# Differential attention: the u units in front of the second pair of q/k units, and the Fourier transforms spread over the heads

**Profiler page.** The page is one execution under the profiler, slowest core; times in us unless marked ns, Lnnn a source line. Parts: engine busy times, 40 slices in busy tenths (PEclk is TensorE's granted clock), DMA queues, the critical chain, the costliest instruction groups (busy, mean ns, idle before and its releaser), DMA issues.

```text
span 1024.2 us, 13567 instructions
## 1 busy us (share of the span) xinstructions
PE 971.4 (95%) x5056; PEld 798.9 (78%) x5056; DVE 613.6 (60%) x1029; ACT 478.0 (47%) x753; POOL 135.6 (13%) x112
## 2 busy tenths in 40 slices
PE   8999999998999897998999999998898999999995
PEld 5999678686878775876778888876887778888884
DVE  3787777566474656676565454447575656454544
ACT  5665555544485543474244434343466235343330
POOL 5633874100100001001000000001000110000001
PEclk9999999999999899999999999999999999999998
DMA  8644222345343214532246555543523226555521
GB/s 325 228 169 155 93 78 83 123 164 197 133 137 111 83 42 174 206 124 83 83 164 246 168 202 175 199 161 133 206 91 116 83 83 230 187 194 190 185 83 42
DMA packets 21947, 151.78 MB, mean 148 GB/s; under 512 B 2560, under 2 KB 2944, under 8 KB 3968
## 3 DMA queue, kind: packets, MB, share of 16 engines
q1 hardware_dynamic: 19872, 142.62, 39.1%
q10 hardware_dynamic: 2016, 8.34, 2.2%
HBM read 149.90 MB, written 1.05 MB: 147 GB/s over the span
## 4 chain that ended last, share of the span: by engine, by line
PE 81%; DVE 9%; ACT 5%; issue 2%; DMA 1%; POOL 1%; SPq 0%; POOLq 0%; DVEq 0%; ACTq 0%
PE ps L469 16%; PE ps L475 16%; PE ps L471 16%; PE ps L1009 4%; PE ps L498 3%; PE ps L500 3%; PE ps L502 3%; PE ps L536 2%; PE ps L518 2%; DVE wlo L1615 2%; ACT whi L1181 2%; PE ps L1026 1%; PE ps L632 1%; PE ps L1070 1%; PE ps L635 1%
## 5 line engine op out<-in xcount | busy, mean ns | idle before, releaser
L1181 ACT CAST whi<-raw 128x2048 fp32r<-128x2048 f32 x134 | 255.5, 1911 | 176.6 <-PE ps L475 145.8
L1615 DVE TENSOR_TENSOR wlo<-raw,whi 128x1024 fp32r<-128x1024 f32 x134 | 172.9, 1290 | 164.1 <-ACT whi L1181 163.8
L469 PE MATMUL ps<-whi,ahi 128*128 128x512 f32 (+1 forms) x480 | 188.9, 393 | 4.8 <-DVE alo L2050 4.8
L471 PE MATMUL ps<-wlo,ahi 128*128 128x512 f32 (+1 forms) x480 | 186.9, 389 | 0.0
L475 PE MATMUL ps<-whi,alo 128*128 128x512 f32 (+1 forms) x480 | 181.8, 390 | 0.0
L1621 DVE TENSOR_TENSOR wlo<-raw,whi 128x1024 fp32r<-128x1024 f32 x112 | 136.4, 1218 | 0.0
L469 PE MATMUL ps<-whi,bhi 128*128 128x512 f32 (+1 forms) x302 | 118.5, 393 | 6.4 <-DVE blo L1632 2.9
L471 PE MATMUL ps<-wlo,bhi 128*128 128x512 f32 (+1 forms) x302 | 116.0, 384 | 0.0
L469 PEld LDWEIGHTS ps<-whi,ahi 128*128 128x128 f32 x480 | 90.9, 189 | 26.2 <-DVE alo L2050 7.9
L475 PEld LDWEIGHTS ps<-whi,alo 128*128 128x128 f32 x480 | 90.7, 189 | 18.5
L471 PEld LDWEIGHTS ps<-wlo,ahi 128*128 128x128 f32 x480 | 90.9, 189 | 18.0
(11 more groups left out here) (273 smaller groups left out, 1550.0 us busy)
## 6 DMA issues: line engine op xcount, KB each, us to landing
raw<-in_wstream SPq DMA_DIRECT2D x134, 1024.0 KB, 4.8
par<-in_params ACTq DMA_DIRECT2D x5, 1024.0 KB, 6.8
tab<-in_tables ACTq DMA_DIRECT2D x1, 1354.0 KB, 7.7
res<-in_x SPq DMA_DIRECT2D x2, 512.0 KB, 4.6
out<-res SPq DMA_DIRECT2D x2, 512.0 KB, 2.6
par<-in_params ACTq DMA_DIRECT2D x1, 512.0 KB, 9.2
arena<-in_wf ACTq DMA_DIRECT2D x2, 256.0 KB, 5.9
arena<-in_wsmall ACTq DMA_DIRECT2D x1, 256.0 KB, 8.2
```

Source lines behind the costliest of these rows:

```text
L469: pe.matmul(banks[b][:, 0:cw], h_, wh[:, i, c], start=st, stop=False, skip_group_check=True)
L471: pe.matmul(banks[b][:, 0:cw], h_, wl[:, i, c], start=False, stop=False, skip_group_check=True)
L1181: act.copy(whi[:, u % SPL, :], raw[:, u % RAW, :]).then_inc(w_hi, 1)
L1615: dve.tensor_tensor(wlo[:, u % SPL, c], raw[:, u % RAW, c], whi[:, u % SPL, c].bitcast(F32), ALU.subtract).then_inc(w_lo_v, 1)
```

**Starting point.**

| | before |
|---|---|
| time, median of 3 runs | 1026.09 us (1021.88 to 1029.63) |
| the profiled execution's own time | 1026.04 us |
| its span | 1024.2 us |
| mean granted TensorE clock | 0.984 of full speed |
| TensorE (PE) busy | 971.4 us, 95% |
| VectorE (DVE) busy | 613.6 us, 60% |
| ScalarE (ACT) busy | 478.0 us, 47% |
| the chain that ended last | TensorE 81%, VectorE 9%, ScalarE 5% |

**Reference program.**

```python
def second_block(x, ...):
    h = layer_norm(x, ln_in_g, ln_in_b)
    for l in range(DEPTH):                       # DEPTH = 2
        proj = jnp.einsum('bsd,de->bse', h, w_in[l])        # 1024 -> q 512, k 512, v 512, u 512
        ...
        a = diff_attention(q, k, v, lam, lam_init, subln_g[l])
        f = fourier_mix(u, w_f[l], b_f[l])
        mix = jnp.einsum('bse,ed->bsd', jnp.concatenate([a, f], axis=-1), w_o[l])
        h = layer_norm(ALPHA * h + mix, ln1_g[l], ln1_b[l])
        h = layer_norm(ALPHA * h + swiglu(h, w_gu[l], w_down[l]), ln2_g[l], ln2_b[l])

def diff_attention(q, k, v, lam, lam_init, subln_g):        # per head
    s = q_c @ k_c.T * scale - slope * dist                  # c = 0, 1
    p = softmax(s);  o = (p[0] - lam * p[1]) @ v
    o = o * rsqrt(mean(o * o) + eps) * subln_g * (1 - lam_init)

def fourier_mix(u, w_f, b_f):                               # per group g
    f = fft(fft(u_g, axis=features), axis=rows).real
    y_g = f @ w_f[g] + b_f
```

**Change tried.** The order of the weight units becomes `vu` 0 and 1, `qk` 0 and 2, `vu` 2 and 3, `qk` 1 and 3. The 48 pieces follow that order: the 16 of u first (8 before the first head's step, 8 in it), then 16 for each q/k unit in the steps of the second and third heads. The Fourier steps are spread over the steps of heads 2 to 7, at most one of each kind in a head; before, they stood in steps 6 to 9. The points at which ScalarE and VectorE split the next unit move accordingly, with no units ahead of the named one.

```diff
-        plan += [("vu", l, 0), ("vu", l, 1)] + [("qk", l, i) for i in QK_ORDER]
-        plan += [("vu", l, 2), ("vu", l, 3)]
+        plan += [("vu", l, 0), ("vu", l, 1), ("qk", l, 0), ("qk", l, 2)]
+        plan += [("vu", l, 2), ("vu", l, 3), ("qk", l, 1), ("qk", l, 3)]
...
-D_SPLITS = {0: ("qk", 1), 1: ("qk", 3), 2: ("vu", 2), 4: ("vu", 3), 6: ("w_o", 2)}
+D_SPLITS = {0: ("qk", 3), 1: ("w_o", 2), 3: ("w_o", 3), 5: ("w_o", 0), 6: ("w_o", 1)}
 def side_pieces(h):
-    return (0, 12, 22, 32, 36, 40, 44)[h + 2] if h < 5 else 48
+    return (0, 8, 16, 32)[h + 2] if h < 2 else 48
 def fourier_steps(h):
-    return {6: [("pq", 0), ("f", 0)], 7: [("pq", 1), ("fy", 0), ("f", 1)],
-            8: [("pq", 2), ("fy", 1), ("f", 2)],
-            9: [("pq", 3), ("fy", 2), ("f", 3), ("fy", 3)]}.get(h, [])
+    return {2: [("pq", 0)], 3: [("f", 0), ("pq", 1)], 4: [("fy", 0), ("f", 1), ("pq", 2)],
+            5: [("fy", 1), ("f", 2), ("pq", 3)], 6: [("fy", 2), ("f", 3)], 7: [("fy", 3)]}.get(h, [])
...
 # TensorE, side_piece(n): n < 16 are now the u pieces, the rest the q/k pieces
-                            pe.wait_ge(qk_done, 4 * l + 3 + t)      # u into bank G[t]
+                            pe.wait_ge(qk_done, 4 * l + 1 + t)
-                            pe.wait_ge(qk_done, 4 * l + i + 1)      # q/k into bank G[i]
+                            pe.wait_ge(u_done, T * l + i + 1)
 def o_banks():
-                    pe.wait_ge(u_done, T * (l + 1))
+                    pe.wait_ge(qk_done, 4 * (l + 1))
                     pe.wait_ge(do_ss, T * (l + 1))
...
 # ScalarE
-                split.until(("qk", l, 0))
-                qk_out(0)
-                split.until(("qk", l, 2))
-                qk_out(2)
+                split.until(("qk", l, 2), 0)
+                qk_out(0)
+                split.until(("qk", l, 0))
+                qk_out(2)
+                split.until(("qk", l, 1), 0)
...
                     if h == 0:
-                        qk_out(1)
-                    if h == 1:
-                        qk_out(3)
-                    if h == 5:
                         made(act, ("vu", l, 3))
                         for t in range(T):
                             act.copy(u2[:, t, :], G[t]).then_inc(u_done, 1)
+                    if h == 1:
+                        qk_out(1)
+                    if h == 2:
+                        qk_out(3)
                     if h in D_SPLITS:
-                        split.until((D_SPLITS[h][0], l, D_SPLITS[h][1]))
+                        split.until((D_SPLITS[h][0], l, D_SPLITS[h][1]), 0)
 # VectorE
-                for i in QK_ORDER[:2]:
-                    split.until(("qk", l, i))
+                split.until(("qk", l, 0))
+                split.until(("qk", l, 1), 0)
...
-                        split.until((D_SPLITS[h - 1][0], l, D_SPLITS[h - 1][1]))
+                        split.until((D_SPLITS[h - 1][0], l, D_SPLITS[h - 1][1]), 0)
...
                     dve.tensor_reduce(oss[:, NH * t:NH * t + NH], ...).then_inc(do_ss, 1)
-                    fourier_lo(2 + t)
```

More of the change, by code:

```diff
@@ L984, in side_piece @@
                 def side_piece(n):
[L987 to L990, removed]
-                            pe.wait_ge(qk_done, 4 * l + i + 1)
[L992 to L998, removed]
+                    if n < 16:
+                        i, t, k = n // 8, n // 4 % 2, n % 4
                         name, o = ("vu", l, 2 + i), G[t]
                         if i == 0 and k == 0:
-                            pe.wait_ge(qk_done, 4 * l + 3 + t)
+                            pe.wait_ge(qk_done, 4 * l + 1 + t)
                         s = unit_ready(name)
@@ L1007, in side_piece @@
                                  (alo[:, 4 * i + k, tt], whi[:, s, cc]))
+                    else:
+                        i, c, k = n // 16 - 1, n // 8 % 2, n % 8
+                        name, o = ("qk", l, (1, 3)[i]), G[i][:, c * S:(c + 1) * S]
+                        if n % 16 == 0:
+                            pe.wait_ge(u_done, T * l + i + 1)
+                        s = unit_ready(name)
+                        cc = slice(k * S + c * P, k * S + (c + 1) * P)
+                        first, last, done = k == 0, k == KT - 1, n % 16 == 15
+                        steps = ((whi[:, s, cc], ahi[:, k, :]), (whi[:, s, cc], alo[:, k, :]),
+                                 (wlo[:, s, cc], ahi[:, k, :]))
                     for j, (a, b) in enumerate(steps):
```

**Effect.** Change in run time: +3.0%.

The changed kernel takes 1056.95 us (median of 4 runs, 1056.08 to 1057.85); the kernel before, run beside it, 1026.19 us. The ratio is 1.0302 (95% interval 1.0262 to 1.0342): slower by 30.8 us. The profiled execution has a span of 1054.9 us, 30.7 us above the one before, and a mean granted TensorE clock (the share of full speed that the chip let TensorE run at) of 0.968, where it was 0.984.

What follows compares the result with a forecast made beforehand. The prediction took TensorE, busy 95% of the span, as the bound. Per layer 4.4 + 5.5 + 2 + 2.5 - 3.7 = 10.7 us, about 21 us in all, taken as 18, gave 1044 us, range 1031 to 1056.

Steps and rivals of the forecast that it cites:

- What goes: Waits of the packed transforms for ScalarE's copies vanish: 4.9 + 1.3 + 1.1 = 7.3 us over both layers.
- The tail: Attention's end, before the output projection: TensorE idle through six VectorE operations of 0.69 us, about 4.4 us a layer.
- The heads: From the fifth head on, TensorE waits for a shared PSUM bank: 5 to 6 us a layer, 2 at the last head.
- the third fill of a head: From the fifth head on, it needs the Fourier output's bank: some 2.8 us, with about 1.6 us of TensorE work.
- The last head's wait: At the last head, whose combination comes behind the chain of exponentials, copy and subtraction: 2 us a layer.
- The pieces: Projection pieces wait for copies of u and the late split of the last q/k unit: 2 to 3 us a layer.
- its work stays the same, so only its idle time can change: Premise for TensorE over the whole kernel: unchanged matmul work, so only idle time was counted; no size of its own.
- so about 21 us; I take 18, since some of these waits will overlap: Sum over both layers: 10.7 us a layer, about 21 us, lowered to 18 for overlapping waits.
- The other side: ScalarE and VectorE keep ahead, no bank waits: 9 us of tail against 7 saved, 1028 us; within 1%: 0.20.

**Why the prediction was wrong.**

The forecast was slower, 1044 us with a range of 1031 to 1056; the kernel took 1056.95 us. The direction and the places of the waits were right; the size was not.

**Main cause.** The change makes TensorE wait for ScalarE and VectorE in places where it did not, and the idle time takes its granted clock (the share of full speed that the chip lets it run at) down. The whole loss lies in the two attentions and the two output projections behind them, which took 193.7 us in place of 163.0. With matmuls on constants laid into the waits, so that the granted clock stayed at 1.00 there, they took 184.9 us. So of the 30.7 us 21.9 are waits and 8.8 are the clock.

Split by the parts of the change, half of the loss or more belongs to the Fourier transforms spread over the heads. With the transforms alone put back where they were, the kernel took 1036.8 us, 20.2 us less; the attentions and projections were 15.7 us shorter. The rest, 10.5 us by the times and 14.9 in the attentions and projections, stayed with the new order of the weight units.

**What goes: right.** The prediction let the transforms' waits for ScalarE's copies (7.3 us) vanish. They did; of the 7.3 us, the 1.3 us for the copy of u came back ahead of the projection pieces.

**The tail: right.** It said that TensorE would stand idle for about 4.4 us a layer under VectorE's scaling, squares and sums, which four transform steps had covered before. It waited 4.32 us. With one group's steps put back there and the clock held at 1.00 by matmuls on constants, the attention was 2.4 us a layer shorter than with such matmuls alone (71.92 to 69.50 us).

**The heads: right.** It put 5 to 6 us a layer on the third fill of a head, which needs a bank that ScalarE copies only behind two exponentials. The three waits were 1.97, 1.43 and 2.06 us, 5.46 in all. The weight cast, which it set ahead of the exponentials in three heads, stood there in two. With the copy put in front of the exponentials the waits for the Fourier output fell from 10.9 to 4.8 us over both layers and the kernel took 1049.5 us. The last head's wait was 1.29 us, below the 2 us that it was given.

**The pieces: right.** 2 to 3 us a layer were expected for the copy of u and the late split of the last q/k unit; the waits were 0.67 and 1.67 us, and 0.32 more for the copy of the last q/k unit. That is their price in the changed kernel, not the price of the new order by itself: with the transforms put back late the order still cost 7.6 us in the first layer (89.06 against 81.50 us).

**The step that failed: "its work stays the same, so only its idle time can change".** The work did stay the same, but not the time it takes. Before, the granted clock was 1.00 in both attentions and projections. After, it was 0.91 in the attentions and 0.92 and 0.90 in the projections: a row transform (a Fourier step) that took 1.95 us took 3.51 right after a wait of 1.97 us, the value products of the last heads 2.86 in place of 1.94, and the first matmuls of the output projection 0.63 in place of 0.39, behind the 4.32 us of the tail. TensorE's busy time rose by 4.1 and 3.8 us in the two attentions and by 1.7 and 2.1 us in the projections, 11.7 us for the same instructions; 8.8 us came back when the clock was held. The other 2.9 us lay in time that ScalarE and VectorE would have kept TensorE waiting anyway: at a steady clock the waits came to 21.9 us more than before, where the idle time of the changed kernel had grown by 19.0. The sum had no term for slower matmuls.

The Trainium skill describes a case of this kind in "TensorE: Matmul & The Clock Gate", section "A second HAM failure mode: psum-queue depth-cycling": TensorE idles briefly and often between groups of matmuls as it cycles through PSUM banks, the clock swings between its two levels, and throughput falls. The trace agrees: the three waits in the heads are for two shared PSUM banks, none is over 2.1 us, and the granted clock of the attention falls to 0.91.

**The second, smaller step: "so about 21 us; I take 18, since some of these waits will overlap".** The sum was 10.7 us a layer; at a steady clock 10.95 us were measured. Taking off 3 us for an overlap that no row showed was an error. With the sum as it stood and the clock's 8.8 us, the forecast would have been 1026.1 + 21.4 + 8.8 = 1056.3 us. Part of so close a match is luck: the waits that were priced, read one by one in the first layer of the changed kernel, come to 13.7 us less the 4.2 of idle time before, which is 9.5. Over both layers its idle time grew by 19.0 us, close to the 18 that were taken, so the size of this second miss depends on how it is counted; the slower matmuls are missing either way.

**The other side: did not happen.** 1028 us would have needed ScalarE and VectorE to stay ahead of TensorE in the heads. Both had idle time (in the 74.5 us of the first attention VectorE was busy for 41.9 us and ScalarE for 39.8), but each head's operations are strictly ordered behind that head's scores: in the fifth head's step VectorE stood idle for 2.12 us until ScalarE's copy, and TensorE 1.97 us until VectorE had subtracted.

**What to carry to other kernels.**

Where TensorE runs almost without a gap, price each new wait twice: its length, and the matmuls behind it at the lower clock; here that added 4 us to every 10 us of waiting. The rate is not fixed: with the new order alone, 3.6 us more of idle time came with 3.9 us of slower matmuls. Matmuls on constants laid into the waits, into banks whose contents nothing reads any more, each group shorter than its wait, separate the two costs in one run (measure one first). Work that covers another engine's serial stretch, as the last transforms covered VectorE's six operations, is not made better by coming earlier, and a shared bank handed on behind two exponentials is handed on late.

**What the runs showed of the hardware.**

- Short waits were enough to take the granted clock down. With one group's steps back behind the heads no wait of the attention was over 2.0 us, yet the attention ran at 0.86 and its last 20 us at 0.58; a transform there took 3.73 us in place of 1.95.
- A matmul of 128x512 on constants in full f32 occupies TensorE for 0.82 to 0.86 us, in two entries of the trace that start about 0.43 us apart: eight in a row took 6.5 us, three 2.6.
- The stretch between the two attentions whose matmuls no kernel changed, from the first layer norm behind the first output projection to the second layer's first scores, took 229.06 to 232.14 us from kernel to kernel. The waits in it were the same to 0.1 us where they were compared; the granted clock was not: at the entry of the second layer it was 0.81 in 9 us of the kernel before, and 1.00 in the corresponding 9 us of the changed one. Differences of 3 us between two single profiles say nothing on the change here, which is why the windows of the attentions and projections are set beside the times.
